# A causal convolution with 8 phases in place of 4, its outputs copied back to channels ahead of the layer norm

## The edit

The convolution has 8 phases and 16 channels in a group: 32 groups with 5 products of 128 columns each, four groups to a PSUM bank (a quad). ScalarE copies each quad to a staging buffer, DMAs bring it back to channels in float32, and only then are bias, square, sums, layer norm and silu made, on tiles of channels by 512 positions; mean and mean square have a product each, for each tile. All pooling steps on VectorE stand in the loop over `up`, and tap matrices (each for two groups) follow them. Squares of the memory tokens stand behind gate 19 on ScalarE (before: 13). The ring's `wo` blocks are loaded behind the copies back.

```diff
-NG = 16
-NTAP = 9
+NPH = 8
+NG = 32
+NTAP = 5
+LN_BEHIND = {2: (0,), 3: (1,), 5: (2,), 8: (3,), 9: (4,), 10: (5,), 11: (6,), 12: (7,)}
...
 # TensorE
-                def ln_sum(m):
-                    pe.wait_ge(dve_tiles, ("ysadd", p, m))
-                    mm = pe.matmul(PS[bank_of["lnsum", p]][:], ONESP, SQB[(2 * m + 1) % 4][:], m == 0, m == NG // 2 - 1)
+                def ln_sum(n):
+                    h, c = divmod(n, 4)
+                    pe.wait_ge(act_tiles, ("ys", p, n))
+                    for key, sq in ((("lnmu", p, h), SQB[2 * (n % 2)]), (("lnsq", p, h), SQB[2 * (n % 2) + 1])):
+                        if c == 0:
+                            held(key)
+                            opened(bank_of[key], key, dve_tiles)
+                        mm = pe.matmul(PS[bank_of[key]][:], ONES5[:], sq[:], c == 0, c == 3)
...
+                def conv_quad(q):
+                    out = opened_next(("cv", p, q), act_tiles)
+                    for e in range(4):
+                        g = 4 * q + e
+                        tw = TW[g // 2 % 6]
+                        pe.wait_ge(dve_tiles, ("tap", p, g // 2))
+                        for m in range(NTAP):
+                            col = (g % 2 * NTAP + m) * 128
+                            mm = pe.matmul(out[:, e * NB:(e + 1) * NB], tw[:, col:col + 128], CV[g][:, NHALO - m:NHALO - m + NB], m == 0, m == NTAP - 1)
...
-                    for g in ((0,), (1, 2), (3, 4), (5,))[u]:
-                        conv_group(g)
+                    if u >= 1:
+                        conv_quad(u - 1)
-                for q in range(5):
-                    conv_group(6 + 2 * q)
-                    conv_group(7 + 2 * q)
-                    gate_half(q)
-                    ln_sum(q + 2)
+                for q in range(3, NQ):
+                    conv_quad(q)
+                    gate_half(q - 3)
+                    for n in LN_BEHIND.get(q - 3, ()):
+                        ln_sum(n)
...
-                    if n == 13 and p in (0, 3):
+                    if n == 19 and p in (0, 3):
                         held(("memsum", p))
...
 # ScalarE
+                def conv_quad(q):
+                    act.wait_ge(pe_sums, ("cv", p, q))
+                    act.activation(STG[q % 4], ps(("cv", p, q))[:], AF.Copy).then_inc(*act_tiles.up(("cv", p, q)))
+                def ln_tiles(n):
+                    h, c = divmod(n, 4)
+                    if h == 0:
+                        for r in range(8):
+                            act.wait_ge(yc_full[8 * c + r], p)
+                    act.activation(SQB[2 * (n % 2)][:], y, AF.Identity, bias=bias, scale=1.0)
+                    act.activation(SQB[2 * (n % 2) + 1][:], y, AF.Square, bias=bias, scale=1.0).then_inc(*act_tiles.up(("ys", p, n)))
...
+                for n in range(8):
+                    h, c = divmod(n, 4)
+                    act.wait_ge(dve_tiles, ("ln", p, h, c))
+                    act.activation(half(A_[c], h), half(YC[c], h), AF.Silu, bias=vcol(LB + 16 + c), scale=vcol(LB + 12 + c)).then_inc(*act_tiles.up(("silu", p, h, c)))
+                    if n % 2:
+                        k, s = gate_at(12 + n // 2)
+                        act.activation(parked[n // 2], ps(("gate", p, k, s))[:], AF.Copy).then_inc(*act_tiles.up(("gate", p, k, s)))
-                for n in range(10, 22):
+                for n in range(16, 22):
                     gate_sigmoid(n)
-                    if n == 13:
+                    if n == 19:
                         # four parked sigmoids, then in passes 0 and 3 the squares of the memory tokens
...
 # VectorE
                 for u in range(4):
+                    for step in range(u + 1):
+                        pool_step(u, step)
+                    pool_end(u)
+                    if u >= 1:
+                        tap_matrix(2 * u + 4)
+                        tap_matrix(2 * u + 5)
+                for g in range(12, 16):
+                    old_y(g - 12, g - 11)
+                    tap_matrix(g)
+                old_y(4, 8)
...
 # SyncE, back to channels
+                    sp.wait_ge(act_tiles, ("cv", p, q))
+                    for e in range(4):
+                        r = 4 * (q % 2) + e
+                        sp.dma(YC[c][NC * r:NC * (r + 1), :], STG[q % 4][:, e * NB:(e + 1) * NB]).then_inc(*yc_full[4 * q + e].up(p))
...
 # GpSimd
+                fill(place[p, "m3"] + 1)
...
+                pool.wait_ge(act_tiles, ("cv", p, 7))
+                for r in range(8):
+                    pool.wait_ge(yc_full[24 + r], p)
```

More of the change, by code:

```diff
@@ L18 @@
 EPS = 1e-6
-NVL = 212
-NV = 440
-NG = 16
-NTAP = 9
-TWG = NTAP * 4
+NVL = 176
+NV = 368
+NPH = 8
+NC = 128 // NPH
+NG = 32
+NQ = NG // 4
+NB = T // NPH
+NTAP = 5
+NHALO = NTAP - 1
+TWG = NTAP * NPH
 def block_table():
@@ L113, in prep_vecs @@
         v[:, b + 0:b + 8] = inp["mix_norm_g"][l].reshape(8, 128).T
[L114 to L120, removed]
+        v[:, b + 8:b + 12] = inp["conv_dw_b"][l].reshape(4, 128).T
+        v[:, b + 12:b + 16] = inp["conv_ln_g"][l].reshape(4, 128).T
+        v[:, b + 16:b + 20] = inp["conv_ln_b"][l].reshape(4, 128).T
+        v[:, b + 20:b + 28] = inp["pool_scale"][l].reshape(8, 128).T
+        v[:, b + 28:b + 36] = inp["xattn_norm_g"][l].reshape(8, 128).T
+        v[:, b + 36:b + 44] = inp["ffn_norm_g"][l].reshape(8, 128).T
+        v[:, b + 44:b + 176] = inp["ffn_dw_w"][l].reshape(3, 44, 128).transpose(2, 1, 0).reshape(128, 132)
     v[:, 2 * NVL:2 * NVL + 8] = inp["mem_norm_g"].reshape(8, 128).T
@@ L125, in prep_taps @@
 def prep_taps(inp):
-    out = np.zeros((2, NG, 32, 4, NTAP, 4), np.float32)
+    out = np.zeros((2, NG, NC, NPH, NTAP, NPH), np.float32)
     for l in range(2):
-        w = inp["conv_dw_w"][l].reshape(31, NG, 32)
-        for j in range(4):
+        w = inp["conv_dw_w"][l].reshape(31, NG, NC)
+        for j in range(NPH):
             for m in range(NTAP):
-                for jo in range(4):
-                    lag = 4 * m + jo - j
+                for jo in range(NPH):
+                    lag = NPH * m + jo - j
                     if 0 <= lag <= 30:
@@ L138, in prep_masks @@
     p = np.arange(128)
[L139 to L142, removed]
+    return np.ascontiguousarray((p[:, None] // NPH) == (p[None, :] // NPH)).astype(np.float32)
 class Signal:
@@ L289, in build_nc @@
         TAPt = sb("TAP", 2 * NG * TWG, BF16)
-        MASKt = sb("MASK", 256, BF16)
+        MASK = sb("MASK", 128, BF16)
+        ONES5 = sb("ONES5", 128, BF16)
         INVC = sb("INVC", 16, F32)
@@ L296, in build_nc @@
         RSB = sb("RS", T, F32)
-        CVH = sb("CVH", 2 * NG * 8, BF16)
+        CVH = sb("CVH", 2 * NG * NHALO, BF16)
         UPH = sb("UPH", 2 * 4 * 16, F32)
         FH = sb("FH", 2 * 44 * 2, BF16)
-        SPARE = sb("SPARE", 4096, BF16)
+        VO3 = sb("VO3", 2048, BF16)
         ARB = 44032
@@ L320, in build_nc @@
         GLU = [arena(c * 2048, T, BF16) for c in range(4)]
[L321 to L327, removed]
-        MG = [arena(16640 + i * 2048, T, BF16) for i in range(8)]
[L329 to L332, removed]
+        CV = [arena(8192 + g * 2 * (NB + NHALO), NB + NHALO, BF16) for g in range(NG)]
+        CVA = arena(8192, NG * (NB + NHALO), BF16)
+        STG = [arena(16640 + i * 2048, ST, F32) for i in range(4)]
+        YC = [arena((0, 4096, 24832, 28928)[c], T, F32) for c in range(4)]
+        A_ = [arena(8192 + c * 2048, T, BF16) for c in range(4)]
+        UP = [arena(24832 + i * 4160, 1040, F32) for i in range(2)]
+        MG = [arena(16640 + i * 2048, T, BF16) for i in range(8)]
+        ZP = [arena(33152 + c * 2048, T, BF16) for c in range(4)]
+        TW = [GBt[:, 4 * T + i * 256 * NTAP:4 * T + (i + 1) * 256 * NTAP] for i in range(3)]
+        TW += [arena(41344, 256 * NTAP, BF16)]
+        TW += [F[i][:, 0:128 * NTAP].bitcast(BF16) for i in range(2)]
+        GATE45 = TW[3]
         AQA = arena(0, 8192, BF16)
-        VOA = [arena(hd * 4096, 2048, BF16) for hd in range(3)] + [SPARE[:, 0:2048]]
-        EXS = [SPARE[:, 2048 + i * ST:2048 + (i + 1) * ST] for i in range(2)]
+        VOA = [arena(hd * 4096, 2048, BF16) for hd in range(3)] + [VO3[:, 0:2048]]
+        EXS = [F[2 * i][:, ST:ST + ST // 2].bitcast(BF16) for i in range(2)]
         PR = [arena(16384 + c * 2048, T, BF16) for c in range(8)]
@@ L386, in build_nc @@
         cv_full = [signals.dma("cv_full%d" % g) for g in range(NG)]
-        ac_full = [signals.dma("ac_full%d" % g) for g in range(NG)]
+        yc_full = [signals.dma("yc_full%d" % g) for g in range(NG)]
         xt_full = [[signals.dma("xt_full%d_%d" % (s, c)) for c in range(8)] for s in range(2)]
@@ L594, in conv_group @@
[L594 to L602, removed]
+                def ln_sum(n):
[6 more added lines that the diff above has]
+                        mm = pe.matmul(PS[bank_of[key]][:], ONES5[:], sq[:], c == 0, c == 3)
+                    mm.then_inc(*pe_sums.up(("lnsum", p, n)))
+                    if c == 3:
```

(180 more changed lines are left out.)

98 lines of the change are left out of this document (26 added, 72 removed).

## The computation

```python
h = rms_norm(x, mix_norm_g[l])
proj = h @ w_in[l]                                  # (B,S,N_IN)
a, gl, u_pool, g_conv, g_pool = jnp.split(proj, split_at, axis=-1)
# branch A
yc = a * jax.nn.sigmoid(gl)                         # (B,S,512)
yc = causal_dwconv(yc, conv_dw_w[l]) + conv_dw_b[l] # 31 taps, each channel by itself
yc = jax.nn.silu(layer_norm(yc, conv_ln_g[l], conv_ln_b[l]))
yc = yc @ w_conv_out[l]                             # (B,S,D)
# branch B: trailing means over 2, 4, 8, 16 positions minus the token
zp = multiscale_pool(u_pool)                        # (B,S,4,128)
yp = jnp.einsum("bsgc,gcd->bsgd", zp, w_pool_grp[l]).reshape(b, s, d) * pool_scale[l]
merged = jax.nn.sigmoid(g_conv) * yc + jax.nn.sigmoid(g_pool) * yp
x = x + merged @ w_out[l]
```

## Where the time went without the edit

| | |
|---|---|
| median of 3 runs | 3763.52 us |
| profiled execution | 3762.83 us, span 3761.3 us |
| PE busy | 3688.6 us (98%) |
| PEld (weight loads) busy | 1763.0 us (47%) |
| DVE busy | 2574.0 us (68%) |
| ACT busy | 1881.0 us (50%) |
| granted TensorE clock | 0.998 |
| chain that ended last | PE 91%, DVE 3%, ACT 2%, issue 2%, DMA 1% |

### Its profile

The page is one execution under the profiler, slowest core; times in us unless marked ns, Lnnn a source line. Parts: engine busy times, 40 slices in busy tenths (PEclk is TensorE's granted clock), DMA queues, the critical chain, the costliest instruction groups (busy, mean ns, idle before and its releaser), DMA issues.

```text
span 3761.3 us, 54895 instructions; the slowest of 8 cores (3756.8 to 3761.3 us)
## 1 busy us (share of the span) xinstructions
PE 3688.6 (98%) x17693; PEld 1763.0 (47%) x18048; DVE 2574.0 (68%) x3336; ACT 1881.0 (50%) x3753; POOL 420.0 (11%) x577
## 2 busy tenths in 40 slices
PE   7999999999999999999999999999999999999998
PEld 3454444544444445444455444545445444454443
DVE  4558765587657976579675596655976579665777
ACT  4546434564554644555454564445645455454544
POOL 1210012100021000210002100021000210003000
PEclk9999999999999999999999999999999999999999
DMA  8683454834753346234576634637358334352342
GB/s 160 130 152 54 71 98 85 152 54 82 149 156 62 54 80 117 71 61 83 109 146 131 122 68 79 104 74 134 58 95 170 121 61 83 66 107 72 62 83 64
DMA packets 114276, 364.88 MB, mean 97 GB/s; under 512 B 12496, under 2 KB 47568, under 8 KB 89680
## 3 DMA queue, kind: packets, MB, share of 16 engines
q0 software_dynamic: 42624, 275.11, 42.1%
q1 hardware_dynamic: 71376, 86.24, 7.7%
HBM read 569.27 MB, written 33.55 MB: 160 GB/s over the span
## 4 chain that ended last, share of the span: by engine, by line
PE 91%; DVE 3%; ACT 2%; issue 2%; DMA 1%; SPq 0%; POOL 0%; DVEq 0%; ACTq 0%; POOLq 0%
PE ps L204 91%; DMA AR<-AR 1%; DVE X L210 1%; DVE H L220 1%; DVE F L210 1%; ACT AR L207 0%; ACT RS L207 0%; ACT SQ L207 0%; DMA AR<-xT 0%; DVE SQ L210 0%; ACT F L207 0%; DVE X L220 0%; DVE AR L210 0%; ACT L207 0%; DVE AR L220 0%
## 5 line engine op out<-in xcount | busy, mean ns | idle before, releaser
L204 PE MATMUL ps<-H,RING 128*128 128x512 bf16 x9526 | 2128.8, 379 | 26.3 <-DVE H L220 14.2
L204 PEld LDWEIGHTS ps<-H,RING 128*128 128x128 bf16 x9728 | 950.8, 98 | 1157.3 <-issue 37.3
L204 PE MATMUL ps<-AR,RING 128*128 128x512 bf16 (+1 forms) x4512 | 982.3, 373 | 5.4
L207 ACT ACTIVATE AR<-ps 128x512 bf16<-128x512 f32 (+2 forms) x1032 | 572.1, 585 | 581.1 <-PE ps L204 577.6
L220 DVE SCALAR_TENSOR_TENSOR F<-AR,VEC,F 128x1024 f32<-128x1024 bf16 (+1 forms) x552 | 682.5, 1236 | 101.8 <-ACT F L207 62.0
L204 PEld LDWEIGHTS ps<-AR,RING 128*128 128x128 bf16 x4608 | 450.8, 98 | 517.6
L207 ACT ACTIVATE SQ<-X 128x512 bf16<-128x512 f32 x384 | 240.9, 630 | 528.0 <-DVE X L210 527.4
L210 DVE TENSOR_TENSOR X<-ps,X 128x512 f32<-128x512 f32 x512 | 342.3, 686 | 234.2 <-PE ps L204 218.3
L229 POOL DMA_DIRECT2D RING<-wst x270 | 144.9, 540 | 2259.2 <-PE ps L204 2223.7
L207 ACT ACTIVATE GB<-F 128x1024 bf16<-128x1024 f32 (+1 forms) x216 | 205.2, 965 | 327.1 <-DVE F L220 327.0
L220 DVE SCALAR_TENSOR_TENSOR H<-X,VEC,RS 128x512 bf16<-128x512 f32 x320 | 229.3, 768 | 103.2 <-ACT RS L207 103.2
(11 more groups left out here) (88 smaller groups left out, 2171.3 us busy)
## 6 DMA issues: line engine op xcount, KB each, us to landing
RING<-wst POOLq DMA_DIRECT2D x166, 1024.0 KB, 12.4
RING<-wst POOLq DMA_DIRECT2D x64, 704.0 KB, 8.6
RING<-wst POOLq DMA_DIRECT2D x32, 768.0 KB, 11.5
AR<-AR SPq DMA_DIRECT2D x256, 64.0 KB, 2.2
X<-xT SPq DMA_DIRECT2D x64, 256.0 KB, 12.0
yT<-X SPq DMA_DIRECT2D x64, 256.0 KB, 4.8
AR<-xT SPq DMA_DIRECT2D x40, 256.0 KB, 12.0
WX<-wst POOLq DMA_DIRECT2D x8, 1280.0 KB, 20.1
```

What stands on the lines that cost most here:

```text
L204: return Counted() if self.h is None else self.h.matmul(out, lhsT=lhsT, rhs=rhs, start=start, stop=stop)
L207: return Counted() if self.h is None else self.h.activation(out=out, in_=in_, func=func, **kw)
```

## Measured

The edit cost 1.1% of the run time.

The changed kernel takes 1.011 times as long as the one before (95% interval 1.0094 to 1.0127): its profiled execution took 3803.97 us against 3762.83 us, 41 us more.

What follows compares the result with a forecast made beforehand. The prediction took TensorE to bound the mixer, busy 98% of the span. To 3763.5 us it added 12 for the passes, 16 for the memory's squares and 4 for full banks: about 3795 us, range 3757 to 3832.

Steps and rivals of the forecast that it cites:

- the cheaper convolution: Convolution on TensorE: 12.8 us a pass against 15.7, with little of the rest kept, as VectorE paces the loop.
- The wait at quad 5: Before quad 5 in pass 1: VectorE's pooling and tap matrices end at about 566 us, TensorE ready at 562 to 564.
- One product of 128 columns: Convolution products on TensorE: 80 ns each, taken between about 55 ns by columns and 98 ns for a weight load.
- The passes: Each of 8 passes costs 1 to 2 us more, about 12 us in all.
- The extra sums: Layer norm on TensorE: 8 more sums of 512 columns at 0.22 us, 1.7 us back.
- The memory's squares: Passes 0 and 3, ahead of the branches: TensorE waits 8 us for ScalarE's late squares, twice, 16 us.
- The full banks: Some full PSUM banks behind the late sigmoids add perhaps 4 us in all.
- The other side: Products at column speed, VectorE keeps pace, ScalarE's tail hides, only extra sums count: 42 us saved, 3721 us.

## Review

### Why the prediction was right, and which of its steps were not

**The time held, with a gain that was spent.** The forecast was 3795 us, slower by 31 us; measured were 3804 us, slower by 41. Its main claim was that the cheaper convolution would be paid away because VectorE paces the loop. The main cause of the outcome is that and one thing more: two chains of almost equal length hold TensorE back in the middle of the mixer. One is VectorE's order, with ten pooling steps ahead of the last tap matrices (the convolution's weights). The other is SyncE's row of 64 copies a pass at 0.58 us each, where the kernel before had 32: 32 forward ones into the layout by phases stand ahead of the copies back to channels, for which ScalarE's squares and TensorE's sums wait. With the tap matrices moved ahead the kernel took 3795 us; with the 32 forward copies made as 4 (the same bytes, landing in another order), 3801 to 3804 us; with both, 3754 to 3758 us, 49 us less than the changed kernel and 0.2% below the one before. The forecast had only the first of the two chains. It spoke of copies nowhere, and its cure alone would have brought 9 us.

**The wait at quad 5.** A quad is four groups of the convolution, and the sixth, quad 5, is the first whose tap matrices stand behind all pooling. Forecast: tap matrices ready at about 566 us in pass 1, TensorE ready at 562 to 564. Measured, less the 15.26 us by which pass 1 began later: 582.16 - 15.26 = 566.9 us and 577.0 - 15.26 = 561.7 us. VectorE's chain, counted from its rows, was right to a microsecond. The wait was 5.2 us in place of the 2 to 4 forecast, as TensorE came a little earlier and VectorE a little later than thought.

**One product of 128 columns.** Forecast: 80 ns, a guess between 55 and 98. This was the step that was mis-sized: measured were 56 ns, from ten products in 0.72 us with 0.22 us of latency. The weight load of 98 ns, as its row shows it, doesn't space products. The Trainium skill, "TensorE: Matmul & The Clock Gate", section "Wait — 56ns, not 53.3ns?", has 55.6 ns for 128 columns back to back at the full clock; the trace agrees. The Trainium skill's same page, section "Back-to-back issue gap", has about 81 ns for a stream of weight loads and products, and by it the guess would have stood; here the measurement decides against it. What TensorE saved ahead of quad 5 became waiting; behind it the 60 products left in a pass were 1.4 us cheaper than forecast.

**The clock.** The forecast priced waits by their length alone. Behind the 5.16 us wait in pass 1 the granted clock was 0.50 (1.2 GHz) and the next 28 products took 1.6 us more; with TensorE kept busy through the wait that pass got 1.4 us of it back. By the Trainium skill, "TensorE: Matmul & The Clock Gate", section "What's actually happening", activity releases the throttle and idleness brings it back; the trace shows the fall behind the wait. This term was missing. Over the span the mean granted clock went from 0.998 to 0.991, by which I estimate 0.009 x 3802 - 0.002 x 3761 = 27 us, if TensorE had work in all of that time. That the missing clock and the products priced too high offset each other behind quad 5, 1.6 against 1.4 us a pass, is luck.

With the clock's term the account closes to some 3 us: the convolution takes 1152 x 0.109 - 1280 x 0.056 = 54 us less; 64 more sums of 0.216 us, 14 us more; the listed waits 57 us more (99.0 against 41.6); the clock some 27 us more. The sum is 44 us more, measured were 41.

**The passes.** Forecast: 1 to 2 us more each, 12 in all. From pass 0's branches on, seven passes cost 25.4 us. Some 8 us of it are the memory's part in pass 3, so 2.5 us a pass are left; pass 1's branches began at 625.96 - 15.26 = 610.7 us against 608.2. The term was too small, and the largest part that it lacked is the clock's. Pass 0 cost 14.7 us up to its branches, 5.6 of them for the memory, and the other 9 are more than its share: three of its quads waited for forward copies (5.4 us), and four sums for squares (5.4 us).

**The extra sums.** Forecast: 1.7 us a pass. With 6 products a pass left out, 1.0 us a pass of their 1.3 was gained, so they cost nearly what they last.

**The memory's squares.** Forecast: TensorE waits for the last of them and loses 8 us, in two passes, 16 us. Measured: the idle in front of the first sum is 4.15 us in either pass, but the eight sums then keep the pace of the squares (0.3 us each), and the branches begin behind the last square, 5.6 us late. With the halved clock behind it (0.50 again) that is some 6 us in pass 0 and 8 in pass 3, 14 us in all. Place and size were nearly right. It was no loss that a local cure removes: with the squares moved ahead of the sigmoids the kernel took 3809 to 3812 us, since VectorE drained the branches' banks no earlier behind the silus (16.68 us in both kernels) and TensorE waited 5.3 us there.

**The full banks.** Forecast: perhaps 4 us. The changed kernel's list of waits has none behind the late sigmoids above 0.4 us, so this term came to nothing.

**The other side.** Forecast: 3721 us if products run at column speed, VectorE keeps pace and the tail hides. Products do run at column speed. With both chains shortened, 3754 us were reached: 11 us of waits for squares, 8.2 us for the memory and 8.9 us for a copy in pass 0 were still there, so 3721 was too hopeful.

### What to carry to other kernels

When work leaves the bounding engine, list every chain that ends in the same stretch, the queue that issues small DMAs among them: 64 issues at 0.58 us are 37 us a pass, where the products they serve take 9 us. If curing the largest wait gives a small part of what it should (9 us of 46 here), look at once for what the trace now names in its place, and try the two cures together before the theory is dropped. Price a wait of some microseconds on TensorE with its halved clock behind it: here 5.2 us cost 6.8. And an order that only lets TensorE start earlier gains nothing where the engine behind it, here VectorE draining the branches' banks, is no earlier.

### What the runs showed of the hardware that was not expected

- Products of 128 columns with a weight load for each ran one every 56 ns at the full clock, although one load shows 98 ns.
- VectorE's multiply that splits positions into phases took 0.69 us with 4 phases and 1.07 us with 8, for the same 512 elements (PSUM read and bfloat16 written). It was not on the path: in pass 1 VectorE idled 2.7 us behind it.
- Copies of 64 KB within SBUF that GpSimd issued landed in 7.1 us in a pass where 24 transfers of 256 KB ran beside them, and in 2.3 us in a pass without such transfers, like those that SyncE issued (2.3 to 2.4 us).
